# Four of a head's eight chunks turned by DMA transposes instead of TensorE, and SiLU on ScalarE in the first layer

## The chip, the cores and the metric

One core of a Trainium2 chip. TensorE (PE) multiplies and transposes, VectorE (DVE) and ScalarE (ACT) do the elementwise work, GpSimd (POOL) does small jobs and issues some DMAs, SyncE (SP) issues the other DMAs. The metric is device microseconds (us) of one execution, lower is better.

## The reference, cut to what matters

Two post-norm layers on x of 1024 tokens by 1024 columns, float32. The first is an mLSTM mixer with 8 heads of 256 output columns, the second a pooling mixer. Each branch is multiplied by silu(z). The change touches the first layer only:

```python
proj = x @ w_in                                   # 1024 x 6160
xm, z, o_pre = proj[..., :E], proj[..., E:2 * E], proj[..., 2 * E:3 * E]
xc = silu(causal_dwconv(xm, conv_w, conv_b))      # 4 taps over time
q, k = xch @ w_q * DK ** -0.5, xch @ w_k          # per head, from xc
v = xmh @ w_v                                     # per head, from xm
h = mlstm_chunkwise(q, k, v, i_pre, log_sigmoid(f_pre))   # 8 chunks of 128 tokens
hn = (h - mean) * rsqrt(var + eps) * norm_g       # per token and head
hb = sigmoid(o_pre) * hn + skip * xc
branch = (hb * silu(z)) @ w_out
x = layer_norm(alpha * x + branch)
```

## The kernel before, in words

Every float32 product is made of three passes with operands split into a high and a low part (hi*hi, hi*lo, lo*hi): ScalarE rounds the high part, VectorE subtracts it for the low part, and TensorE runs the passes (`split`, lines 2917 to 2919). The big matrix products use a seven-product scheme (Strassen's): a head's columns of `w_in` come in three pairs, x, z and o of that head (`X_OF`, `Z_OF`, `O_OF`), each pair is seven products (numbers 1 to 7), and a product is twelve 128x512 matmuls. `PRODUCTS_A` gives their order; in it the products of one pair interleave with those of the next. Here X1 means product 1 of the pair x, and so on. A ring of four (`RING_A`) holds the rounded weights, so `in_high` (ACT, L1199) and `in_low` (DVE, L1936) of a product can run only when the product four places earlier is done.

Between products TensorE does the head's own work. The eight chunks of head h - 1 run while the products of head h run: chunk 0 after X1, 1 after O4 of the head before, 2 after X2, 3 after O3, 4 after X6, 5 after X7, 6 after X5 and 7 after Z1. A chunk is `outputs` (L3091 to L3101) and then `scores` of the next chunk (L3073, L3076). `outputs` waits for `chunk_low`, that is for `low_s` on VectorE (L2045). The chunk's result goes from PSUM to `num` on ScalarE (`take_num`, L1344), where time lies on partitions and the 256 columns of the head lie along the row.

The rest of the layer wants columns on partitions. So the normalised `num` (`norm_head`, ACT, L1349, for chunks 0 to 3 and then 4 to 7) is turned by TensorE: `turn` (L3112) makes four 128x128 transposes into a PSUM bank. A head has four turns, m = 0 to 3: chunks 0 to 3 for columns 0 to 127 (m = 0, after chunk 6) and for 128 to 255 (m = 1, after chunk 7), then chunks 4 to 7 in the same way (m = 2 after Z6, m = 3 after Z7). VectorE takes each turned bank in `y_turned` (L2111), adds the skip term in `y_finish` (L2117), makes the differences that the next product needs (`h_difference`, L2127), and SP stores them (`store_h`, L801).

SiLU of z and of the convolution is made of tanh: ScalarE takes tanh (`tanh_z` L1245, `tanh_conv` L1270) and VectorE multiplies by (1 + tanh) (`gate_out_z` L1980, four of 512 columns in a head; `gate_conv` L1998, two of 1024). The factors of one half go into `cols` once, in `scale_columns`. tanh, exp and the copies use one table of ScalarE's functions, so in the loop over heads no table is loaded.

Each engine's order is written out by hand: `first_half(h)`, `second_half(h)`, `next_head(h)` for ScalarE and VectorE, a plain list before the first head and `first_layer_out` behind the last. Every engine works strictly in its order and waits at semaphores. SP's order over a head is two halves of the weights of pair z (`load_in`), `load_qkv`, the halves of pair o, `load_rows`, and the stores.

The second layer and the product with `w_out` (from about 700 us on) are not touched.

## Time and profile before

| | |
|---|---|
| median of 3 runs | 1388.83 us (1388.03 to 1390.25) |
| the profiled execution's own time | 1386.92 us |
| its span, first to last instruction | 1385.1 us |
| mean granted TensorE clock | 0.999 |
| TensorE, VectorE, ScalarE, GpSimd busy | 99%, 82%, 55%, 11% |

The span is what the trace holds; the execution's own time adds 1.8 us around it. Times below are from the start of the span. PEld is the load of a matmul's stationary operand, which overlaps the matmul before it.

### The profile page before, as it was taken

Reading aid. Unit: us, or ns where it says so; the run is one execution under the profiler, and the core shown is the slowest. Engines: PE = TensorE matmul, PEld = TensorE weight load, DVE = VectorE, ACT = ScalarE, POOL = GpSimd, SP = SyncE. Lnnn points to the kernel's source line nnn. Section 1 sums busy time; section 2 is a strip of 40 time slices with the busy share of each in tenths; the row PEclk is TensorE's granted clock in tenths of the full one; section 3 lists DMA queues with packets and bytes.
Section 4 is the critical chain, followed back from the end, with each engine's and each line's share of the span. In section 5 each row is a group of like instructions: output and inputs, shape, how many; then the busy total and the mean of one; then the engine's idle time right before and its main releaser. Section 6 shows DMA issues by size and latency. Waiting matters only on the chain.

```text
span 1385.1 us, 19027 instructions
## 1 busy us (share of the span) xinstructions
PE 1373.4 (99%) x6602; PEld 1151.3 (83%) x6602; DVE 1136.5 (82%) x1858; ACT 755.0 (55%) x1319; POOL 148.0 (11%) x246
## 2 busy tenths in 40 slices
PE   9999999999999999999999999999999999999997
PEld 7888888888888888888888888888888888888886
DVE  7989899898998989899864546796877878789876
ACT  5775766657576674757733436564333334336340
POOL 1002011010201101010000001101111111100021
PEclk9999999999999999999999999999999999999999
DMA  6115344262533426245497767434656556699651
GB/s 235 49 39 145 96 122 114 74 182 54 139 98 110 127 76 175 62 138 189 140 332 236 228 187 224 136 120 106 170 155 168 157 139 161 175 298 335 203 197 77
DMA packets 103809, 213.44 MB, mean 154 GB/s; under 512 B 11010, under 2 KB 27906, under 8 KB 102562
## 3 DMA queue, kind: packets, MB, share of 16 engines
q1 hardware_dynamic: 90914, 178.66, 38.5%
q0 software_dynamic: 12800, 33.56, 12.6%
q8 instruction: 53, 0.87, 0.3%
q14 instruction: 42, 0.34, 0.1%
HBM read 170.11 MB, written 75.63 MB: 177 GB/s over the span
## 4 chain that ended last, share of the span: by engine, by line
PE 95%; DVE 3%; ACT 1%; issue 0%; DMA 0%; POOL 0%; DVEq 0%; SPq 0%; ACTq 0%; POOLq 0%
PE wide L2917 21%; PE wide L2919 20%; PE wide L2918 20%; PE ps_state L2919 3%; PE ps_state L2918 3%; PE ps_state L2917 3%; PE ps_inter L2918 2%; PE ps_inter L2917 2%; PE ps_inter L2919 2%; PE ps_intra L3096 2%; PE ps_intra L2917 2%; PE ps_s L2917 2%; PE ps_intra L2919 2%; PE ps_s L2918 2%; PE ps_s L2919 2%; PE ps_intra L2918 2%
## 5 line engine op out<-in xcount | busy, mean ns | idle before, releaser
L2918 PE MATMUL wide<-xa,inb 128*128 128x512 f32 x576 | 224.6, 390 | 0.0
L2917 PE MATMUL wide<-xb,inb 128*128 128x512 f32 x472 | 189.4, 401 | 0.8 <-DVE inb L1936 0.8
L2919 PE MATMUL wide<-xb,inb 128*128 128x512 f32 x472 | 184.3, 390 | 0.0
L2918 PEld LDWEIGHTS wide<-xa,inb 128*128 128x128 f32 x576 | 108.4, 188 | 20.3
L2918 PE MATMUL wide<-xa,blk 128*128 128x512 f32 x320 | 124.5, 389 | 0.0
L2919 PEld LDWEIGHTS wide<-xb,inb 128*128 128x128 f32 x472 | 88.6, 188 | 19.1
L2917 PEld LDWEIGHTS wide<-xb,inb 128*128 128x128 f32 x472 | 88.8, 188 | 18.0 <-DVE inb L1936 1.1
L2917 PE MATMUL wide<-xb,blk 128*128 128x512 f32 x256 | 99.7, 389 | 0.0
L2919 PE MATMUL wide<-xb,blk 128*128 128x512 f32 x256 | 99.6, 389 | 0.0
L1853 ACT ACTIVATE wy<-wy_raw 128x1024 fp32r<-128x1024 f32 x56 | 59.4, 1062 | 61.1 <-DMA wy_raw<-y_block 60.8
L2917 PE MATMUL wide<-xa,inb 128*128 128x512 f32 x208 | 83.3, 401 | 0.6 <-DVE inb L1936 0.6
L2919 PE MATMUL wide<-xa,inb 128*128 128x512 f32 x208 | 81.3, 391 | 0.0
L2556 DVE TENSOR_TENSOR mw<-mw_raw,mw 128x1024 fp32r<-128x1024 f32 x53 | 63.1, 1220 | 21.4 <-ACT mw L1705 21.3
L2918 PEld LDWEIGHTS wide<-xa,blk 128*128 128x128 f32 x320 | 60.1, 188 | 12.5
L2801 DVE TENSOR_TENSOR wy<-wy_raw,wy 128x1024 fp32r<-128x1024 f32 x56 | 66.0, 1219 | 5.2 <-ACT wy L1853 4.9
L1717 ACT ACTIVATE blk<-a_raw 128x512 fp32r<-128x512 f32 x64 | 40.1, 627 | 44.4 <-PE wide L2919 20.5
L1989 DVE SCALAR_TENSOR_TENSOR xx<-xx,cols 128x1024 f32<-128x1024 f32 x48 | 61.4, 1280 | 0.7
L2588 DVE TENSOR_TENSOR blk<-a_raw,blk 128x512 fp32r<-128x512 f32 x64 | 43.9, 686 | 17.4 <-ACT blk L1717 17.2
L1705 ACT ACTIVATE mw<-mw_raw 128x1024 fp32r<-128x1024 f32 x53 | 53.8, 1054 | 7.8 <-DMA mw_raw<-h_block 7.8
L2917 PEld LDWEIGHTS wide<-xb,blk 128*128 128x128 f32 x256 | 48.1, 188 | 10.1 <-issue 0.2
L2919 PEld LDWEIGHTS wide<-xb,blk 128*128 128x128 f32 x256 | 48.1, 188 | 9.9
L1700 ACT ACTIVATE stage<-wide 128x512 f32<-128x512 f32 x24 | 14.2, 596 | 74.4 <-PE wide L2919 74.2
(438 smaller groups left out, 3902.5 us busy)
## 6 DMA issues: line engine op xcount, KB each, us to landing
in_raw<-in_w_in SPq DMA_DIRECT2D x45, 512.0 KB, 4.1
wy_raw<-y_block SPq DMA_DIRECT2D x56, 256.0 KB, 4.3
mw_raw<-h_block SPq DMA_DIRECT2D x53, 256.0 KB, 3.2
m_sum<-in_w_out POOLq DMA_DIRECT2D x48, 256.0 KB, 4.3
h_block<-f_buf SPq DMA_DIRECT2D x48, 256.0 KB, 3.1
w_sum<-in_pool_w_out POOLq DMA_DIRECT2D x48, 256.0 KB, 4.3
a_raw<-in_pool_w_z SPq DMA_DIRECT2D x16, 512.0 KB, 4.1
a_raw<-folded SPq DMA_DIRECT2D x16, 512.0 KB, 4.7
```

What stands on the lines that cost most here:

```text
L1700: act.activation(dst[:, s % STAGES, :], spare_banks[spare_bank(("F", s))], ACT.Copy).then_inc(fold_taken, 1)
L1705: act.activation(hi, raw, ACT.Copy).then_inc(mw_hi, 1)
L1717: act.activation(blk_hi_at(i), block_raw(i), ACT.Copy).then_inc(blk_hi, 1)
L1853: act.activation(hi, raw, ACT.Copy).then_inc(wy_hi, 1)
L1989: ins = dve.scalar_tensor_tensor(out=xc_at(h, j), in0=xm_at(h, j, i), scalar=cols[:, at:at + 1], in1=xc_at(h, j), op0=ALU.mult, op1=ALU.add)
L2556: dve.tensor_tensor(lo, raw, hi.bitcast(F32), ALU.subtract).then_inc(mw_lo, 1)
L2588: dve.tensor_tensor(blk_lo_at(i), block_raw(i), blk_hi_at(i).bitcast(F32), ALU.subtract).then_inc(blk_lo, 1)
L2801: dve.tensor_tensor(lo, raw, hi.bitcast(F32), ALU.subtract).then_inc(wy_lo, 1)
L2917: pe.matmul(dst, a[0], b[0], start=first, stop=False, skip_group_check=more)
L2918: pe.matmul(dst, a[0], b[1], start=False, stop=False, skip_group_check=more)
L2919: return pe.matmul(dst, a[1], b[0], start=False, stop=last, skip_group_check=more)
L3096: mm = pe.matmul(ps_intra[:, 0:DV + 1], qw[:, tile(c)], state[:, :], start=False, stop=True)
```

## The change

- Turns m = 0 and m = 1 of heads 0 to 6 leave TensorE. ScalarE's `part_turn` copies the normalised chunks 0 to 3 of `num` as 16-bit halves (low halves, then high halves) into `apart`, two copies of 128x1024. SP's `move_turned` issues two DMA transposes of 128x1024 16-bit elements (256 KB each) into `turned_halves`. ScalarE's `join_turn` puts the halves together again in `joined`, two more copies of 128x1024. `y_turned` 0 and 1 read `joined` in SBUF. Turns 2 and 3 stay on TensorE (`turn_late`), as do all four of the last head.
- `apart` and `joined` lie where `qT` and `kT` lie, `turned_halves` where the first half of `num` lies; so `part_turn` waits for the head's last `scores`.
- `tanh_z` and `tanh_conv` become `silu_z` and `silu_conv`, in place, with ScalarE's Silu; `gate_out_z` and `gate_conv` are gone, and `scale_columns` makes one step instead of three. Silu's table is loaded before the first `silu_z` of a head, and exp's again by `preload_act_table(ACT.Exp)` after the last.
- The lists of ScalarE and VectorE are laid out anew in `first_half` and `second_half`, in part in `next_head` and ahead of the first head; SP loads the second half of pair o earlier.

```diff
+                turned_halves = sA("turned_halves", [P, 2 * NC * (DV + 1)], U16, whole)
...
+                apart = sA("apart", [P, 2, S], U16, whole)
+            with ExitStack() as whole:
+                joined = sA("joined", [P, 2, HALF], F32, whole)
...
+        def turned_at(part):
+            return turned_halves[:, part * S:(part + 1) * S].rearrange("p (n t) -> p n t", t=P)
...
+            def move_turned(h):
+                sp.wait_ge(h_apart, h + 1)
+                for part in range(2):
+                    sp.dma_start_transpose(turned_at(part), apart[:, part, :]).then_inc(h_moved, 16)
...
             for h in range(1, HEADS):
                 load_in(3 * h + 1, 0)
                 load_in(3 * h + 1, 1)
+                move_turned(h - 1)
                 load_qkv(h)
                 load_in(3 * h + 2, 0)
+                load_in(3 * h + 2, 1)
                 load_rows(h)
-                store_h(h - 1, 1, 2)
-                load_in(3 * h + 2, 1)
-                store_h(h - 1, 5, 3, 7)
+                store_h(h - 1, 1, 2, 5, 3, 7)
                 if h < HEADS - 1:
                     load_in(3 * h + 3, 0)
...
-            def tanh_z(h, n):
-                ready, value, (j, m) = ((in_c11, 3 * h + 2, (0, 0)), (in_c22, 3 * h + 2, (1, 1)), (in_c21, 3 * h + 2, (1, 0)),
-                                        (in_c12, 3 * h + 2, (0, 1)))[n]
-                act.wait_ge(ready, value)
-                if n >= 2:
-                    act.wait_ge(z_gated, 4 * h + n - 1)
-                elif n and h:
-                    act.wait_ge(*h_stored(h - 1, 5))
-                elif h:
-                    act.wait_ge(z_gated, 4 * h - 1)
-                dst = o_buf[:, 0, half(1)] if n % 2 else z_gate[:, :]
-                act.activation(dst, z_buf[:, j, half(m)], ACT.Tanh, scale=0.5).then_inc(z_tanh, 1)
+            def silu_z(h, n):
+                ready, (j, m) = ((in_c11, (0, 0)), (in_c22, (1, 1)), (in_c21, (1, 0)), (in_c12, (0, 1)))[n]
+                act.wait_ge(ready, 3 * h + 2)
+                act.activation(z_buf[:, j, half(m)], z_buf[:, j, half(m)], ACT.Silu).then_inc(z_made[n // 2], 1)
...
-            def tanh_conv(h, j):
+            def silu_conv(h, j):
                 act.wait_ge(conv_ready, 2 * h + 2 - j)
+                act.activation(xc_at(h, j), xc_at(h, j), ACT.Silu).then_inc(xc_ready, 1)
+            def high_xc(h, j):
+                act.wait_ge(xc_ready, 2 * h + 2 - j)
                 if h:
-                    act.wait_ge(turn_full, 4 * h)
+                    act.wait_ge(turn_full, 2 * h)
                 else:
                     act.wait_ge(in_lo, AT_A[1, QUARTER + 3] + 1)
-                act.activation(conv_t[:, j, :], xc_at(h, j), ACT.Tanh).then_inc(conv_tanh, 1)
-            def high_xc(h, j):
-                act.wait_ge(xc_ready, 2 * h + 2 - j)
                 act.activation(xc_hi[:, j, :], xc_at(h, j), ACT.Copy).then_inc(xc_high, 1)
...
             def high_xm(h, n):
-                act.wait_ge(conv_ready, 2 * h + 2)
-                if h == 0:
+                for made in (in_c11, in_c12, in_c21, in_c22):
+                    act.wait_ge(made, 3 * h + 1)
+                if h:
+                    act.wait_ge(turn_taken, 4 * h)
+                else:
...
+            def part_turn(h, part):
+                act.wait_ge(hn_ready, 2 * h + 1)
+                act.wait_ge(s_full, NC * (h + 1))
+                ins = act.activation(apart[:, part, :].rearrange("p (c d) -> p c d", d=DV),
+                                     num[:, 0:4, 0:DV].bitcast(U16).rearrange("p c (d b) -> p c d b", b=2)[:, :, :, part], ACT.Copy)
+                if part:
+                    ins.then_inc(h_apart, 1)
+            def join_turn(h, part):
+                act.wait_ge(h_moved, 32 * (h + 1))
+                ins = act.activation(joined[:, :, :].bitcast(U16).rearrange("p j (c t b) -> p c j t b", t=P, b=2)[:, :, :, :, part],
+                                     turned_at(part).rearrange("p (c j) t -> p c j t", j=2), ACT.Copy)
+                if part:
+                    ins.then_inc(turn_joined, 1)
...
                 take_num(h - 1, 0)
-                tanh_z(h - 1, 2)
-                tanh_z(h - 1, 3)
                 weighted_k(h - 1, 2)
...
                 take_num(h - 1, 6)
+                part_turn(h - 1, 0)
+                part_turn(h - 1, 1)
                 take_num(h - 1, 7)
                 in_high(x + 10)
                 in_high(x + 11)
-                in_high(x + 12)
                 in_snapshot(3 * h + 1, 1)
                 first_tap(h, 1)
+                in_high(x + 12)
+                norm_head(h - 1, 1)
                 in_high(x + 13)
-                high_qkv(h)
-                norm_head(h - 1, 1)
+                join_turn(h - 1, 0)
+                join_turn(h - 1, 1)
                 in_high(x + 14)
             def second_half(h):
...
                 x = AT_A[3 * h + 2, 1] - 14
                 in_high(x + 15)
                 in_snapshot(3 * h + 1, 6)
+                high_qkv(h)
                 in_upper_right(3 * h)
+                first_tap(h, 0)
+                silu_z(h, 0)
                 in_snapshot(3 * h + 1, 5)
                 in_high(x + 16)
                 in_high(x + 17)
+                silu_conv(h, 1)
+                silu_z(h, 1)
                 in_high(x + 18)
                 in_snapshot(3 * h + 2, 1)
-                first_tap(h, 0)
-                tanh_z(h, 0)
-                tanh_z(h, 1)
-                tanh_conv(h, 1)
                 in_high(x + 19)
+                high_xc(h, 1)
+                silu_z(h, 2)
                 in_high(x + 20)
+                high_xm(h, 0)
+                in_upper_right(3 * h + 1)
+                high_xm(h, 1)
+                silu_z(h, 3)
                 in_snapshot(3 * h + 2, 6)
-                in_upper_right(3 * h + 1)
-                high_xm(h, 0)
-                high_xm(h, 1)
-                tanh_conv(h, 0)
-                high_xc(h, 1)
+                silu_conv(h, 0)
+                high_xc(h, 0)
+                act.preload_act_table(ACT.Exp)
                 skip_term(h, 1)
-                high_xc(h, 0)
+                skip_term(h, 0)
                 in_high(x + 21)
...
-            tanh_z(0, 0)
+            silu_z(0, 0)
             in_high(11)
             in_high(12)
-            tanh_conv(0, 1)
-            tanh_z(0, 1)
-            tanh_conv(0, 0)
+            silu_conv(0, 1)
+            silu_z(0, 1)
+            silu_z(0, 2)
+            in_snapshot(2, 6)
+            high_xm(0, 0)
+            silu_conv(0, 0)
+            high_xm(0, 1)
+            in_copy(1, 0, 1)
+            skip_term(0, 1)
+            high_xc(0, 1)
+            high_xc(0, 0)
+            skip_term(0, 0)
             in_high(13)
-            high_xm(0, 0)
-            in_snapshot(2, 6)
-            high_xm(0, 1)
-            skip_term(0, 1)
+            silu_z(0, 3)
+            act.preload_act_table(ACT.Exp)
             in_high(14)
             decay(0, 0)
             in_snapshot(2, 5)
-            high_xc(0, 1)
-            high_xc(0, 0)
-            skip_term(0, 0)
-            in_copy(1, 0, 1)
...
-            def gate_out_z(h, n):
-                j, m = ((0, 0), (1, 1), (1, 0), (0, 1))[n]
-                dve.wait_ge(z_tanh, 4 * h + n + 1)
-                t = o_buf[:, 0, half(1)] if n % 2 else z_gate[:, :]
-                dve.scalar_tensor_tensor(out=z_buf[:, j, half(m)], in0=t, scalar=1.0, in1=z_buf[:, j, half(m)],
-                                         op0=ALU.add, op1=ALU.mult).then_inc(z_gated, 1)
...
-            def gate_conv(h, j):
-                dve.wait_ge(conv_tanh, 2 * h + 2 - j)
-                dve.scalar_tensor_tensor(out=xc_at(h, j), in0=conv_t[:, j, :], scalar=1.0, in1=xc_at(h, j),
-                                         op0=ALU.add, op1=ALU.mult).then_inc(xc_ready, 1)
...
                 at = COL_G + 2 * h + j
-                turned = (ps_inter, ps_s)[m % 2][:, :] if b is None else b
-                dve.wait_ge(turn_full, 4 * h + m + 1)
+                turned = b if b is not None else joined[:, j, :] if m < 2 else (ps_inter, ps_s)[j][:, :]
+                if m < 2 and h < HEADS - 1:
+                    dve.wait_ge(turn_joined, h + 1)
+                else:
+                    dve.wait_ge(turn_full, 2 * h + m + (1 if h == HEADS - 1 else -1))
                 dve.wait_ge(y_ready, 8 * (h + 1))
                 dve.scalar_tensor_tensor(out=o_buf[part], in0=turned, scalar=cols[:, at:at + 1], in1=o_buf[part],
                                          op0=ALU.mult, op1=ALU.mult).then_inc(turn_taken, 1)
...
-                for a, b, f in ((COL_W, COL_G, 0.5), (COL_G, COL_SKIP, 0.25), (COL_SKIP, COL_SCALE, 0.5)):
-                    step(dve.tensor_scalar(cols[:, a:b], cols[:, a:b], f, None, ALU.mult))
+                step(dve.tensor_scalar(cols[:, COL_G:COL_SKIP], cols[:, COL_G:COL_SKIP], 0.5, None, ALU.mult))
...
                 low_k(h - 1, 2)
-                gate_out_z(h - 1, 2)
-                gate_out_z(h - 1, 3)
                 in_sum(3 * h, 3)
...
                 chunk_stats(h - 1, 5)
                 low_s(h - 1, 7)
                 in_sum(3 * h + 1, 0)
-                y_turned(h - 1, 0)
+                chunk_stats(h - 1, 6)
                 in_sum(3 * h + 1, 1)
-                y_turned(h - 1, 1)
-                in_low(x + 10)
-                chunk_stats(h - 1, 6)
-                in_sum(3 * h + 1, 2)
-                in_sum(3 * h + 1, 3)
-                in_join(3 * h, 4)
                 chunk_stats(h - 1, 7)
                 scales(h - 1, 1)
+                in_low(x + 10)
+                in_join(3 * h, 4)
+                in_sum(3 * h + 1, 2)
+                norm_scale(h - 1, 1)
+                in_sum(3 * h + 1, 3)
                 in_low(x + 11)
                 in_join(3 * h + 1, 2)
-                y_finish(h - 1, 0)
-                norm_scale(h - 1, 1)
+                in_low(x + 12)
                 tap(h, 1, 1)
-                in_low(x + 12)
-                y_finish(h - 1, 1)
+                tap(h, 1, 2)
                 in_low(x + 13)
+                y_turned(h - 1, 0)
                 in_low(x + 14)
                 in_low(x + 15)
+                y_turned(h - 1, 1)
                 y_turned(h - 1, 2)
-                y_finish(h - 1, 2)
             def second_half(h):
                 x = AT_A[3 * h + 2, 1] - 14
-                tap(h, 1, 2)
                 tap(h, 1, 3)
-                in_sum(3 * h + 2, 0)
+                y_finish(h - 1, 0)
+                y_finish(h - 1, 1)
+                low_qkv(h)
                 y_turned(h - 1, 3)
                 in_join(3 * h + 1, 5)
+                in_sum(3 * h + 2, 0)
+                y_finish(h - 1, 2)
+                in_sum(3 * h + 2, 1)
                 in_low(x + 16)
                 in_low(x + 17)
-                in_sum(3 * h + 2, 1)
                 in_sum(3 * h + 2, 2)
+                in_sum(3 * h + 2, 3)
                 h_difference(h - 1, 5)
                 y_finish(h - 1, 3)
+                in_low(x + 18)
                 in_join(3 * h + 1, 4)
-                in_sum(3 * h + 2, 3)
                 h_difference(h - 1, 7)
+                in_low(x + 19)
                 h_difference(h - 1, 6)
+                h_difference(h - 1, 4)
                 tap(h, 0, 1)
-                in_low(x + 18)
-                in_low(x + 19)
                 in_low(x + 20)
                 tap(h, 0, 2)
                 tap(h, 0, 3)
-                h_difference(h - 1, 4)
-                gate_conv(h, 1)
                 low_xm(h, 0)
-                low_qkv(h)
-                gate_conv(h, 0)
                 low_xm(h, 1)
+                in_join(3 * h + 2, 2)
                 low_xc(h, 1)
                 low_xc(h, 0)
...
             tap(0, 0, 2)
+            in_low(11)
             operand_lo(17)
             tap(0, 0, 3)
-            in_low(11)
             in_low(12)
             gate_columns()
-            gate_conv(0, 1)
-            gate_conv(0, 0)
             low_xm(0, 0)
-            gate_out_z(0, 0)
             low_xm(0, 1)
             in_join(2, 2)
+            low_xc(0, 1)
+            low_xc(0, 0)
             in_join(2, 5)
             in_low(13)
...
-            def turn_head(h, m):
-                if m == 1:
+            def turn_late(h, m):
+                if m == 3:
                     pe.wait_ge(s_taken, NC * (h + 1))
-                elif m:
-                    pe.wait_ge(turn_taken, 4 * h + m - 1)
-                turn(h, m, (ps_inter, ps_s)[m % 2])
+                turn(h, m, (ps_inter, ps_s)[m - 2])
...
-                if h:
-                    if (kind, q) == (X_OF, 5):
-                        turn_head(h - 1, 0)
-                    elif (kind, q) == (Z_OF, 1):
-                        turn_head(h - 1, 1)
-                    elif (kind, q) == (Z_OF, 6):
-                        turn_head(h - 1, 2)
-                    elif (kind, q) == (Z_OF, 7):
-                        turn_head(h - 1, 3)
+                if h and (kind, q) in ((Z_OF, 6), (Z_OF, 7)):
+                    turn_late(h - 1, 2 if q == 6 else 3)
                 if (kind, q) == (O_OF, 5):
                     values(h)
```

## Rows read from the trace of the kernel before

**Rows 1.** The profile's page: busy time of TensorE, and the chain that ended last.

```profile
PE 1373.4 (99%) x6602; PEld 1151.3 (83%) x6602; DVE 1136.5 (82%) x1858; ACT 755.0 (55%) x1319; POOL 148.0 (11%) x246
...
PE 95%; DVE 3%; ACT 1%; issue 0%; DMA 0%; POOL 0%; DVEq 0%; SPq 0%; ACTq 0%; POOLq 0%
```

**Rows 2.** Busy time by stretch: start:end, length, then each engine's busy time.

```profile
110.80:192.37 81.57, 81.57 (x425) 69.74 (x423) 74.47 (x146) 53.61 (x108) 10.62 (x14) 1.00 0.42 114
...
273.90:355.42 81.52, 81.52 (x424) 69.69 (x423) 73.87 (x145) 53.53 (x108) 10.80 (x15) 1.00 0.41 111
```

**Rows 3.** The chain that ended last: the first and the last turn.

```profile
110.80 0.44 PE ps_inter L3112 x4
...
618.60 0.44 PE ps_s L3112 x4
```

**Rows 4.** TensorE in order of time from turn 0 to turn 2 of one head.

```profile
273.74 0.60 PE L3112 MATMUL ps_inter<-ident,num 128*128 128x128 f32 x4
...
276.92 0.29 PE L3091 MATMUL ps_intra<-xx_lo,sT_hi 128*128 128x258 f32 x1
...
278.07 0.47 PE L2917 MATMUL wide<-xb,inb 128*128 128x512 f32 x1
...
289.07 0.60 PE L3112 MATMUL ps_inter<-ident,num 128*128 128x128 f32 x4
```

**Rows 5.** PEld in order of time at the start of chunk 7.

```profile
276.69 0.19 PEld L3091 LDWEIGHTS ps_intra<-xx_lo,sT_hi 128*128 128x128 f32 x1
```

**Rows 6.** VectorE in order of time between the last scores and chunk 7.

```profile
273.94 0.29 DVE L2029 TENSOR_TENSOR sT<-ps_s,wgt 128x128 f32<-128x128 f32 x1
...
276.07 0.27 DVE L2045 TENSOR_TENSOR sT_lo<-sT,sT_hi 128x128 fp32r<-128x128 f32 x1
```

**Rows 7.** VectorE's groups by line in one head: count, busy, mean ns.

```profile
L1998 DVE SCALAR_TENSOR_TENSOR xx<-conv_t,xx 128x1024 f32<-128x1024 f32 x2 | 2.4, 1218 | 0.0
...
L1980 DVE SCALAR_TENSOR_TENSOR z_buf<-o_buf,z_buf 128x512 f32<-128x512 f32 x2 | 1.4, 683 | 0.0
```

**Rows 8.** ScalarE's copies of 128x1024 by line in the same head.

```profile
L1274 ACT ACTIVATE xc_hi<-xx 128x1024 fp32r<-128x1024 f32 x2 | 2.1, 1051 | 0.0
...
L1311 ACT ACTIVATE xx_lo<-xx 128x1024 fp32r<-128x1024 f32 x1 | 1.1, 1058 | 0.0
```

**Rows 9.** ScalarE in order of time after chunk 6 of that head.

```profile
274.48 0.37 ACT L1344 ACTIVATE num<-ps_intra 128x257 f32<-128x257 f32 x1
277.91 0.39 ACT L1344 ACTIVATE num<-ps_intra 128x257 f32<-128x257 f32 x1 [3.07 <-PE ps_intra L3096]
...
286.33 2.08 ACT L1349 ACTIVATE num<-num,small 128x256 f32<-128x256 f32 x4 [0.78 <-DVE small L2070]
```

**Rows 10.** ScalarE's table load in its order of time.

```profile
41.77 1.28 ACT L1379 ACT_TABLE_LOAD   x1
```

**Rows 11.** DMA issues: count, KB each, median us to landing.

```profile
in_raw<-in_w_in SPq DMA_DIRECT2D x45, 512.0 KB, 4.1
...
h_block<-f_buf SPq DMA_DIRECT2D x48, 256.0 KB, 3.1
...
in_first<-in_w_in SPq DMA_DIRECT2D x2, 512.0 KB, 11.8
```

**Rows 12.** SP's queue in order of time beside the turns.

```profile
281.82 0.33 SPq L774 DMA_DIRECT2D in_raw<-in_w_in  x1
```

**Rows 13.** Ahead of the first head, VectorE in order of time.

```profile
61.20 1.23 DVE L1904 TENSOR_TENSOR xa<-xa_raw,xb 128x1024 fp32r<-128x1024 f32 x1
62.34 1.28 DVE L1989 SCALAR_TENSOR_TENSOR xx<-xx,cols 128x1024 f32<-128x1024 f32 x1
63.53 0.68 DVE L1936 TENSOR_TENSOR inb<-inb_raw,inb 128x512 fp32r<-128x512 f32 x1
```

**Rows 14.** The same stretch on TensorE.

```profile
63.18 0.27 PE L3031 MATMUL ps_inter<-ident,qT 128*128 128x128 f32 x1
64.27 0.50 PE L2917 MATMUL wide<-xb,inb 128*128 128x512 f32 x1 [0.82 <-DVE inb L1936]
```

More of the change, by code:

```diff
@@ L32 @@
 F32R = mybir.dt.float32r
+U16 = mybir.dt.uint16
 P = 128
@@ L232 @@
 VEC_SUM, VEC_M, VEC_ROWS = 2, 14, 16
-VEC_START = 3
+VEC_START = 1
 GATES = 2 * HEADS
@@ L334, in build @@
                 xm_hi = sA("xm_hi", [P, 2, S], F32R, whole)
+            with ExitStack() as whole:
+                apart = sA("apart", [P, 2, S], U16, whole)
+            with ExitStack() as whole:
+                joined = sA("joined", [P, 2, HALF], F32, whole)
             qT = sA("qT", [P, S])
@@ L350, in build @@
             g_packed = sA("g_packed", [P, KT, 2 * HEADS])
-            z_gate = sA("z_gate", [P, HALF])
+            sA("line_z", [P, HALF])
             bias = sA("bias", [P, 1])
@@ L535, in build @@
         in_c12 = sem("in_c12")
-        z_tanh = sem("z_tanh")
-        z_gated = sem("z_gated")
+        z_made = [sem("z_made0"), sem("z_made1")]
         o_tanh = sem("o_tanh")
@@ L540, in build @@
         conv_ready = sem("conv_ready")
-        conv_tanh = sem("conv_tanh")
         xc_ready = sem("xc_ready")
@@ L578, in build @@
         hn_ready = sem("hn_ready")
-        turn_full = sem("turn_full")
+        h_apart = sem("h_apart")
+        h_moved = sem("h_moved")
+        turn_joined = sem("turn_joined")
+        turn_full, LAST_FULL = sem("turn_full"), 2 * (HEADS - 1)
         turn_taken = sem("turn_taken")
@@ L601, in build @@
         fold_taken = sem("fold_taken")
-        x0_hi = sem("x0_hi")
+        x0_hi, X0_HI = h_apart, HEADS - 1
         x0_lo = sem("x0_lo")
@@ L1476, in next_head @@
                 in_high(x + 22)
-                in_high(x + 23)
-                in_high(x + 24)
                 take_v(h, 0)
                 take_v(h, 1)
+                in_high(x + 23)
                 take_v(h, 2)
                 in_snapshot(3 * h + 2, 5)
+                in_high(x + 24)
                 decay(h, 0)
@@ L1516, in first_layer_out @@
                 tanh_o(last, 0)
-                tanh_z(last, 2)
                 decay(last, 1)
-                tanh_z(last, 3)
                 round_s(last, 1)
@@ L2295, in next_head @@
                 x = AT_A[3 * h + 2, 1] - 14
-                in_join(3 * h + 2, 2)
-                gate_out_z(h, 0)
                 low_v(h, 0)
@@ L2301, in next_head @@
                 in_low(x + 22)
-                gate_out_z(h, 1)
                 in_low(x + 23)
@@ L2323, in first_layer_out @@
                 last = HEADS - 1
-                in_join(PAIRS_A - 1, 2)
-                gate_out_z(last, 0)
                 in_join(PAIRS_A - 1, 5)
@@ L2335, in first_layer_out @@
                 low_k(last, 0)
-                gate_out_z(last, 1)
                 low_v(last, 2)
@@ L2342, in first_layer_out @@
                 low_k(last, 1)
-                gate_out_z(last, 2)
                 unit_lo(0)
                 y_factor_o(last, 0)
-                gate_out_z(last, 3)
                 low_k(last, 2)
@@ L2486, in _ @@
             in_low(15)
-            gate_out_z(0, 1)
             weighted_q(0)
@@ L2547, in first_half_lo @@
             def first_half_lo(n):
-                dve.wait_ge(x0_hi, n + 1)
+                dve.wait_ge(x0_hi, X0_HI + n + 1)
                 at = (B11, B21)[n // 4]
```

19 lines of the change are left out of this document (9 added, 10 removed).

## The prediction

> **What bounds the kernel now.** I read the page first, then the busy time by stretch, the chain that ended last, and last each engine in order of time through one head. The page says that TensorE is busy 99% of the span and makes 95% of the chain; VectorE has 3%, ScalarE 1% [rows 1]. An average could hide stages with other limits, so the next question goes to the stage that is changed: in it a head takes 81.5 us and TensorE is busy for all of it, with VectorE at 74 and ScalarE at 53.5 us [rows 2]. The granted clock is 1.00, the 2.4 GHz level, in each such stretch, so it has nothing to give back. TensorE never waits in the loop over heads: a microsecond taken from its list there is a microsecond of the end, and one that VectorE or ScalarE saves is worth nothing, except as room. The reader is to see in the chain that the turns are part of it: each of the 28 turns of heads 0 to 6 stands there with 0.44 us, the first and the last of them in [rows 3].
>
> **What leaves TensorE.** Turns m = 0 and m = 1 of seven heads, 14 turns x 0.44 us = 6.2 us [rows 3]. The start times agree: turn 0 begins at 273.74 and chunk 7 at 276.92 with one product between [rows 4]; the four products from 278.07 to 289.07 take 2.75 us each, so 3.18 - 2.75 = 0.43 us is the turn. Nothing else on TensorE changes.
>
> **What may be lost again at chunk 7.** Chunk 7 waits for `low_s` of VectorE. From the last scores VectorE works without a gap from 273.94 until that subtraction ends at 276.07 + 0.27 = 276.34 [rows 6], and that part of its list is not changed. TensorE loaded the first operand of chunk 7 at 276.69 [rows 5]; with turn 0 gone it will want to at 276.25. So it waits some 0.1 us in each head. Bounds: nothing, if the handoff hides in the load of operands, and 0.2 us if the signal is slow. I take 0.1 x 7 = 0.7 us.
>
> **What is won ahead of the first head.** TensorE's transposes of the gate columns end about 63.3 and its next product starts at 64.27, after 0.82 us idle, released by `in_low` [rows 14]. That subtraction started at 63.53, behind a 1.23 us subtraction and a 1.28 us convolution tap [rows 13]. The new list puts it ahead of both, so it ends near 61.8, if ScalarE's rounding of the same block is there; Silu's table load (1.28 us) [rows 10] now stands before that rounding, which still ends near 61. I take 0.8 us; bounds 0 and 0.8.
>
> **What ScalarE and VectorE get.** Per head ScalarE gets four copies of 128x1024, for which the nearest row is 1.05 us [rows 8], and two table loads of 1.28 us [rows 10]: 4.2 + 2.6 = 6.8 us, so 53.5 becomes 60.3 of 80.6 us. Silu takes the place of tanh one for one. No row has 16-bit elements in every second place; the bounds are 1.05 us and twice that, if such steps halve the rate, and I take 1.05, since a copy that writes runs of 256 with gaps costs 1.06 us, as a whole row does [rows 8]. VectorE loses two `gate_conv` of 1.22 us and four `gate_out_z` of 0.68 us [rows 7], 5.1 us: 74 becomes 69. Neither becomes the bound by its sum; what matters is the place in the order.
>
> **Where the DMA transposes must fit.** This is the one new wait that can reach TensorE, so I laid the new lists on the clock of the head of [rows 4], with turn 0 and turn 1 taken out (0.88 us). `take_num` of chunk 6 ends at 274.85 [rows 9]; two copies later, at 276.9, SP is free to issue the transposes; it stands there already, for its next issue of before comes at 281.82 after a wait, apart from the head's q/k/v weights. Ends of products on TensorE: X4 279.9, Z2 282.7, X3 285.4, Z6 288.2, Z7 291.4, Z5 294.6, O1 297.3. ScalarE comes to `join_turn` only after the second `norm_head` (2.08 us [rows 9]), which now waits behind the rounding for Z7, whose sum VectorE can make only after X4's end: its list then gives 282.5. Add 0.6 rounding, 2.1 norm and 0.6 rounding: the join starts at 285.7 and ends at 287.8. What is queued behind it: ScalarE's `in_high` for O1 and Z4 and the snapshot of Z6, and on VectorE `y_turned` 0 and all after it up to the join of Z5, 8.0 us of work (two roundings, three `y_turned`, a tap, two `y_finish`, `low_qkv`, another `y_turned`, the join). That ends at 295.8, and Z4 wants its bank at 297.3. So 1.5 us are spare on VectorE; on ScalarE, Z5 wants the snapshot of Z6 at 291.8 and gets it near 289.4, so there it is 2.4. The transposes have from 276.9 to 287.2, some 10.3 us.
>
> The trace has no transposing DMA. Nearest rows: 256 KB from SBUF land in 3.1 us [rows 11], two in a row in 6.5 with the 0.33 us of an issue [rows 12]. The slowest transfers of the trace, 512 KB in 11.8 us while all inputs load [rows 11], would make 23.6. I take the near row, as size and source are alike: 6.5 us, hidden with 3.8 us to spare. SP also holds the q/k/v weights and the first half of pair o behind the transposes; if the queue is held for all 6.5 us, the weights of O1 are issued near 283.5 in place of 281.82 [rows 12] and land 4.1 us later, at 287.6, when ScalarE asks for them.
>
> On the transposes the Trainium skill says two things. Its page "Advanced Engine Details and Errata", section "X-Bar Transpose (TRN2)", has them about as fast as regular DMAs, which would leave the sum as it is. Its page "VectorE: DVE Perf Modes", section "The three transpose paths", gives 1309 ns for one 128x128 block by DMA and advises TensorE where PSUM will do; by that, as an estimate, 16 blocks one after another are 21 us. No row here decides between them; the second is the third rival below.
>
> **The sum.** 6.2 - 0.7 + 0.8 = 6.3 us. The profiled execution took 1386.92 us, 1.8 us of it outside the span; it would take 1380.6. It lies 1.9 us under the median of the runs, so the median comes to 1388.83 - 6.3 = 1382.5. Own range: from 1381.7 (no loss at chunk 7) to 1384.5 (0.2 us lost there in each head and nothing won ahead of the first).
>
> **Rivals.**
> 1. *The gain is given back by lists that are too tight.* If 16-bit steps cost double, part and join take 4.2 us more in a head. ScalarE has gaps in this stretch (3.07 us before `take_num` of chunk 7 [rows 9]) and 1.5 us are spare behind, but the DMA starts 2.1 us later and the join ends 2.1 us later still; some 0.5 to 0.9 us of a head would reach TensorE, 3.5 to 6.3 us in all: 1386 to 1389, about 1388. For it: VectorE is at 69 of 80.6 us and every new wait stops a full queue. Against it: the two layouts of [rows 8] cost the same.
> 2. *The transposes land late.* The wait moves from nowhere to `join_turn`, and TensorE stops before Z4 or Z5. It begins to cost at 10.3 us after the issue and outweighs the gain at 11.2, since 0.9 us a head is all there is. At twice the plain transfers, 12.7 us, 2.4 us are lost seven times, 16.8 - 1.0 for what waited already: near 1398. For it: the same engines carry weights, sums and stores at 0.41 of their time [rows 2], and they go in bursts.
> 3. *The transposes go block after block.* Two transfers as slow as the slowest rows, 23.6 us, land 13.3 us late in each head: 93 us, near 1475.
> 4. *The turns that are taken out do not shorten a head*, because VectorE at chunk 7 sets the pace. The part of the gain that can go so is turn 0's, 3.1 us; turn 1 lies behind the wait. That leaves 1385.6, and so even this is a gain.
>
> **How the numbers follow.** Forecast 0.60 and rival 4 0.04, both faster. Rival 1 0.14, which is no change by the bound used here: 0.2% or 2.8 us is about what a measurement of this kernel can tell. Rival 2 0.17 and rival 3 0.05, slower. So faster 0.64, same 0.14, slower 0.22. The range runs from 1381.5 to 1398: it leaves out rival 3, about half of rival 2 and a few cases under the forecast.
>
> **What would show it.** Right: in the profile after, a head takes 80.7 us with TensorE busy throughout; the chain shows two turns of 0.44 us in a head, not four; ScalarE's idle time before `join_turn`, put down to the transposes, is nothing; TensorE's idle before the first product after 63 us is gone. Step by step: `part_turn` and `join_turn` near 1.05 us, the transposes landing within 7 us, a wait of 0.1 us at L3091 for VectorE. Wrong: idle time of ScalarE at `join_turn` above 1.5 us and TensorE idle at L2917 to L2919 in pairs z and o with VectorE's or ScalarE's name on it; more than two table loads in a head; or TensorE's busy time falling by 6 us while the span does not.

## The result

| | median of the runs | lowest to highest | profiled execution | span |
|---|---|---|---|---|
| before, these runs | 1389.54 us (4) | 1388.03 to 1393.43 | 1386.92 us | 1385.1 us |
| after, these runs | 1380.14 us (4) | 1379.71 to 1380.47 | 1379.71 us | 1377.9 us |

The ratio is 0.9928, 95% interval 0.9907 to 0.9949: the changed kernel is faster, by more than was forecast. 1380.14 lies 2.4 us under the forecast of 1382.5 and 1.4 us under the low end of the range. In later rounds the ratio was 0.9942 (0.9929 to 0.9955), which is 6.2 to 9.9 us; the forecast gain of 6.3 lies at the edge of that interval. The profiled executions stand 7.2 us apart, the medians 9.4. That difference between two ways of comparing the same two kernels is what the experiments have to explain.

The page of the changed kernel (busy time of each engine; the chain that ended last) answers to [rows 1]:

```profile
PE 1366.5 (99%) x6546; PEld 1143.8 (83%) x6546; DVE 1099.3 (80%) x1808; ACT 809.0 (59%) x1363; POOL 149.3 (11%) x246
...
PE 96%; ACT 1%; DVE 1%; issue 1%; DMA 0%; POOL 0%; DVEq 0%; SPq 0%; ACTq 0%; POOLq 0%
```

TensorE is still the chain. It has 56 matmuls and 6.9 us less, VectorE has 37 us less and ScalarE 54 us more. Busy time by stretch, from turn 2 of one head to turn 2 of the next, answers to [rows 2] (start:end, length, then PE, PEld, DVE, ACT and POOL, the granted clock, DMA share, GB/s):

```profile
124.64:205.38 80.74, 80.74 (x416) 68.83 (x415) 69.83 (x140) 60.99 (x114) 10.11 (x14) 1.00 0.44 118
205.38:286.05 80.67, 80.67 (x416) 68.69 (x415) 69.73 (x140) 60.71 (x114) 10.66 (x14) 1.00 0.46 118
286.05:366.76 80.71, 80.71 (x417) 68.84 (x415) 69.78 (x140) 60.52 (x113) 11.22 (x15) 1.00 0.46 121
```

A head takes 80.7 us in place of 81.5, and TensorE is busy for all of it; VectorE is at 69.8 and ScalarE at 60.7, as forecast (69 and 60.3). In the chain a head now has two turns ([rows 3] had the first and the last of four):

```profile
205.38 0.44 PE ps_inter L3123 x4
...
208.59 0.44 PE ps_s L3123 x4
```

The new work, by line: ScalarE's two copies, the DMA and SP's queue in the head whose turn 2 is at 286.05 (the first three lines give the duration in ns, least, median and most; the fourth the time from a transpose's issue to its landing):

```profile
L1370 ACT ACTIVATE apart<-num x14: 1044/1048/1049, 111.0 to 596.4; 128x1024 uint16<-128x1024 uint16 x14
...
L1378 ACT ACTIVATE joined<-turned_halves x14: 1334/1358/1372, 121.8 to 607.5; 128x1024 uint16<-128x1024 uint16 x14
...
L813 SPq DMA_TRANSPOSE turned_halves<-apart x14: 1238/1323/2090, 113.0 to 598.7; - x14
...
DMA to landing us min/median/max: 3.1/3.8/6.2
```

```profile
274.44 2.63 SPq L813 DMA_TRANSPOSE turned_halves<-apart x2
277.12 0.58 SPq L799 DMA_DIRECT2D qkv_raw<-in_w_qkv  x1
280.21 8.02 SPq L785 DMA_DIRECT2D in_raw<-in_w_in  x2
288.32 0.39 SPq L806 DMA_DIRECT2D m_bc<-m_rows  x1
```

ScalarE in order of time, the same head, and VectorE's first instructions behind the join:

```profile
280.76 2.06 ACT L1362 ACTIVATE num<-num,small 128x256 f32<-128x256 f32 x4
282.72 0.62 ACT L1216 ACTIVATE inb<-sum_t 128x512 fp32r<-128x512 f32 x1
283.25 2.58 ACT L1378 ACTIVATE joined<-turned_halves 128x1024 uint16<-128x1024 uint16 x2
```

```profile
285.87 0.75 DVE L2138 SCALAR_TENSOR_TENSOR o_buf<-joined,cols,o_buf 128x512 f32<-128x512 f32 x1 [0.64 <-ACT joined L1378]
...
293.26 0.68 DVE L2009 TENSOR_TENSOR z_buf<-wide,z_buf 128x512 f32<-128x512 f32 x1
293.86 0.68 DVE L1995 TENSOR_TENSOR sum_t<-in_raw 128x512 f32<-128x512 f32 x1
```

The join starts at 283.25 with no idle time ahead of it (forecast: 285.7 on before's clock, which is 283.4 here): the transposes were there. It takes 2.6 us for the pair of copies, 0.5 us more than forecast, and VectorE waits 0.64 us for it. Ahead of the first head, TensorE's first product after 63 us no longer waits for VectorE (0.82 us idle in [rows 14]):

```profile
63.22 0.27 PE L3042 MATMUL ps_inter<-ident,qT 128*128 128x128 f32 x1
63.24 0.48 PE L2928 MATMUL wide<-xb,inb 128*128 128x512 f32 x1
...
77.72 0.47 PE L2928 MATMUL ps_inter<-xc_hi,qkv 128*128 128x512 f32 x1 [0.26 <-DVE qkv L2065]
```

### The profile page after: what moved, and what is told of

It is laid out like the page before. It is cut to its first block, busy times and chain, and to the rows that moved or that the text cites. A ratio compares the mean times of both kernels' runs of the same rounds, so it can differ in the third digit from the quotient of the medians.

```text
span 1377.9 us, 18947 instructions
## 1 busy us (share of the span) xinstructions
PE 1366.5 (99%) x6546; PEld 1143.8 (83%) x6546; DVE 1099.3 (80%) x1808; ACT 809.0 (59%) x1363; POOL 149.3 (11%) x246
## 4 chain that ended last, share of the span: by engine, by line
PE 96%; ACT 1%; DVE 1%; issue 1%; DMA 0%; POOL 0%; DVEq 0%; SPq 0%; ACTq 0%; POOLq 0%
PE wide L2928 21%; PE wide L2930 21%; PE wide L2929 21%; PE ps_state L2929 3%; PE ps_state L2930 3%; PE ps_state L2928 3%; PE ps_inter L2928 2%; PE ps_inter L2929 2%; PE ps_inter L2930 2%; PE ps_intra L3107 2%; PE ps_intra L2928 2%; PE ps_s L2928 2%; PE ps_intra L2930 2%; PE ps_s L2929 2%; PE ps_intra L2929 2%; PE ps_s L2930 2%
```

## The experiments

Two theories on the 2.4 us. **Theory 1**: before's median lies above its profiled execution because its lists are so tight that some executions stop TensorE; the change takes that away too. **Theory 2**: the spread belongs to the runs shown and not to the kernel. A third question is how much room the transposes have.

**The kernel before, unchanged** (null_before), and **the changed kernel, unchanged** (after_again).

> The kernel before, unchanged, in five more rounds on one chip. Theory 1 (the 1.9 us between before's profiled execution and its median belong to the kernel: its tight lists on VectorE stop TensorE in some executions): the runs again spread over 3 us or more, with a median of 1388 to 1390. Theory 2 (that spread came from the runs shown and not from the kernel): the runs lie within 1 us of each other, near 1387. The ratio to before is 1 under both.

> The changed kernel, unchanged, in the same rounds. Both theories: a median of 1380.1 and a spread under 1 us. Theory 1 has it 8 to 9.5 us under before's median in these rounds (ratio 0.9932 to 0.9942), theory 2 has it 7 us under (ratio 0.9950).

Measured: null_before 1389.34 us (11 runs, 1387.31 to 1391.88), before in the same rounds 1388.62 (23 runs, 1387.33 to 1391.93), ratio 1.0006. The changed kernel 1380.74 (5 runs, 1379.34 to 1381.90). So theory 2 falls: before's spread comes again in other rounds. Before's profiled execution of 1386.92 was among its shortest. The changed kernel missed what both theories gave it: its runs spread over 2.6 us, not under 1, and its median in these rounds is 1.4 us above its lowest run, beside before's 1.3 to 2.0. So the change takes away less of the spread than theory 1 says.

**All turns back on TensorE** (turns_back), SiLU and the new lists kept:

```diff
-                move_turned(h - 1)
...
-                part_turn(h - 1, 0)
-                part_turn(h - 1, 1)
...
-                join_turn(h - 1, 0)
-                join_turn(h - 1, 1)
...
-                if h and (kind, q) in ((Z_OF, 6), (Z_OF, 7)):
-                    turn_late(h - 1, 2 if q == 6 else 3)
+                if h:
+                    if (kind, q) == (X_OF, 5):
+                        turn_head(h - 1, 0)
...
```

> The changed kernel with all four turns of heads 0 to 6 on TensorE again, so without part, move and join; x*sigmoid(x) on ScalarE and the new lists stay. TensorE has 14 turns of 0.44 us more than in the changed kernel: 1380.1 + 6.2 = 1386.3 us under both theories, if no wait at the turns is new. Against before in the same rounds theory 1 says 2 to 3.5 us faster (ratio 0.9975 to 0.9986), since VectorE has been relieved and before's spread goes; theory 2 says the same time within 1 us (ratio 0.9993 to 1.0007). In the trace both have a head of 81.5 us (80.67 + 0.88).

Measured: 1386.76 us, 11 runs, ten of them from 1386.57 to 1387.19 and one at 1388.55; ratio 0.9984 (0.9976 to 0.9993). That is 1.9 us under before, just short of theory 1's 2 to 3.5; theory 2's "same" begins where the interval ends. What differs from before here is SiLU on ScalarE and the new lists together; no run parts the two. The DMA turns are then worth 1386.76 - 1380.74 = 6.0 us between the medians, as the 14 turns of 0.44 us say (6.2). With ten of 11 runs within 0.62 us, beside 2.6 us over the changed kernel's five in the same rounds, what spread the changed kernel has is not from the lists or SiLU; what it is from was not found. In the trace a head takes 81.6 us, not 81.5. From turn 2 to turn 3 it is 3.27 us, in before 3.20, as turn 2 now waits for the bank that `y_turned` 0 frees later (weight loads of PE; total, times, longest):

```profile
PEld ps_inter L3115 <- DVE o_buf L2130: 1.9, 7, 0.3
```

**Where an execution of before loses time.** Two more profiled executions of it:

> The kernel before, unchanged: one more profiled execution, to see where an execution above 1387.5 us loses its time. Theory 1: wherever a head is longer than 81.6 us, VectorE's sum of pair o's weights waited for its load, or a step behind that sum did. Rival: the longer heads stop at other places.

> The kernel before, unchanged, yet another profiled execution. Theory 1: a head longer than 81.6 us shows VectorE waiting for the load of pair o's weights at its first sum. Rival: the longer heads stop at other places.

They took 1387.42 and 1388.34 us. Laid beside the execution of 1386.92 instruction by instruction, TensorE runs 0.5 us behind it at the end in the first and 1.42 in the second. The second, and null_before (1388.33), lose it at the same two places of the same head: 0.4 us at 543 and 0.56 us at 560. VectorE in order of time in that head, first in the execution of 1387.42, then in that of 1388.34:

```profile
534.33 1.35 DVE L1936 TENSOR_TENSOR inb<-in_raw,inb 128x512 fp32r<-128x512 f32 x2
...
539.67 0.69 DVE L1959 TENSOR_TENSOR sum_t<-in_raw 128x512 f32<-128x512 f32 x1
```

```profile
534.19 2.19 DVE L1936 TENSOR_TENSOR inb<-in_raw,inb 128x512 fp32r<-128x512 f32 x2
...
541.29 0.69 DVE L1959 TENSOR_TENSOR sum_t<-in_raw 128x512 f32<-128x512 f32 x1 [1.02 <-DMA in_raw<-in_w_in]
```

SP's queue and TensorE in the execution of 1388.34:

```profile
536.45 0.33 SPq L774 DMA_DIRECT2D in_raw<-in_w_in  x1
```

```profile
543.39 0.47 PE L2917 MATMUL wide<-xb,inb 128*128 128x512 f32 x1 [0.21 <-DVE z_buf L1973]
560.37 0.39 PE L2917 MATMUL ps_state<-qkv,xm_hi 128*128 128x256 f32 x1 [0.34 <-DVE qkv L2014]
```

Read it from the top. Two rounding remainders take 2.19 us in place of 1.35. They free the buffer, so SP issues the second half of pair o's weights at 536.45 (535.76 in the other execution). It lands 4.8 us later, and VectorE's first sum of these weights stands still for 1.02 us with `y_turned` 3 and the join of Z5 queued behind it. TensorE stops for z_buf and then for the low half of v's input. By its start times it is 0.95 us later behind both. In null_before the two remainders take as long (2.18 us), and the sum waits 1.03 us. These are two executions; 38 of the 59 runs of before are longer than the longest that has a trace (1388.34), and what they stop at was not seen.

**That sum alone moved, in before** (sum_later):

```diff
-                in_sum(3 * h + 2, 0)
                 y_turned(h - 1, 3)
                 in_join(3 * h + 1, 5)
+                in_sum(3 * h + 2, 0)
```

> The kernel before with one step moved: in each head VectorE makes the first sum of pair o's weights (which needs the second half of those weights) after the fourth turn's output and the join of Z5, as the changed kernel does, in place of ahead of them. In before's trace the second half is issued at 535.43 and that sum starts 3.9 us later, while such a load lands in 4.1 us (median); in the second trace of before the load was issued late, the sum waited 1.03 us and TensorE lost 0.98 us behind it. Theory 1 (before's slower executions come from this wait): the median falls from 1388.6 to about 1387.2 and the spread to under 1 us, ratio near 0.999. Rival A (the slower executions have other causes): the same median and spread as before. Rival B (the sum is then too late for its own product): slower than before by 0.5 us a head or more, 1392 or above.

> The kernel before with the first sum of pair o's weights behind the join of Z5, one more profiled execution. If it lies near 1387 us, each head takes 81.5 us; if above 1388, theory 1 is short of a second place, and the trace shows which.

Measured: 1387.20 us, 11 runs from 1386.81, against 1389.01 for before (17 runs); ratio 0.9990 (0.9980 to 1.0001), an interval that still holds no change at all. The median is the one that theory 1 gave, the spread is not: seven runs lie within 0.55 us, four between 1388.5 and 1392.05. The two traces say more than the median, since both had the same long remainders in the same head (2.18 and 2.19 us). The second one (1387.04 us):

```profile
534.18 2.19 DVE L1936 TENSOR_TENSOR inb<-in_raw,inb 128x512 fp32r<-128x512 f32 x2
...
541.19 0.69 DVE L1973 TENSOR_TENSOR z_buf<-wide,z_buf 128x512 f32<-128x512 f32 x1 [0.26 <-ACT z_buf L1216]
541.80 0.68 DVE L1959 TENSOR_TENSOR sum_t<-in_raw 128x512 f32<-128x512 f32 x1
```

The join of Z5 runs ahead at 541.19 (542.56 in the execution of 1388.34), the sum finds its weights there, and TensorE loses nothing in that head, in either trace. So one such wait costs 0.95 us, and one moved line takes it away: shown in two executions with the line and two without it. How much of before's median this wait makes is not shown. What the four longer runs do was not caught in a profile, and stays open.

**SP's old order in the changed kernel** (old_sp):

```diff
                 load_in(3 * h + 2, 0)
-                load_in(3 * h + 2, 1)
                 load_rows(h)
-                store_h(h - 1, 1, 2, 5, 3, 7)
+                store_h(h - 1, 1, 2)
+                load_in(3 * h + 2, 1)
+                store_h(h - 1, 5, 3, 7)
```

> The changed kernel with SyncE's old order: the second half of pair o's weights behind the decay rows and the first two stores of the head before, as in before. In the changed kernel's trace the second half is issued at 287.9 and its first reader starts at 293.86, 6.0 us later; the two stores are done issuing at 291.9, so the load would be issued there and land at about 296.0, 2.1 us late. Theory 1 (this load's room is what keeps the changed kernel steady): 0.5 to 2 us lost in each of seven heads, 1384 to 1394 us. Rival (VectorE's room behind the sum, 80.7 - 69.8 us a head, takes it up): the same as the changed kernel within 1 us, about 1380.5.

Measured: 1410.60 us (1405.34 to 1415.62), 30 us more than the changed kernel and far outside both forecasts. SP's queue and VectorE in one head:

```profile
212.90 0.92 SPq L818 DMA_DIRECT2D h_block<-f_buf  x2
213.93 0.41 SPq L785 DMA_DIRECT2D in_raw<-in_w_in  x1
```

```profile
220.14 0.69 DVE L1996 TENSOR_TENSOR sum_t<-in_raw 128x512 f32<-128x512 f32 x1 [4.27 <-DMA in_raw<-in_w_in]
```

TensorE behind it, and its busy time and granted clock (1.00, then 0.50) ahead of the stop and 1.3 us after its end:

```profile
222.69 0.69 PE L2929 MATMUL wide<-xa,inb 128*128 128x512 f32 x1 [3.04 <-DVE inb L1973]
```

```profile
207.00:219.00 12.00, 12.00 (x58) 9.95 (x57) 8.25 (x11) 9.76 (x14) 2.72 (x3) 1.00 0.65 176
224.00:226.00 2.00, 2.00 (x6) 1.58 (x5) 2.00 (x4) 1.40 (x2) 0.00 (x0) 0.50 0.53 96
```

The load waits on the queue for two stores whose `y_finish` the change has moved back. It is issued at 213.93, lands 6.2 us later and not 4.1, and VectorE waits 4.27 us. TensorE stops at this place in each of the seven heads, for 2.1 to 3.0 us; VectorE's idle time, 10.9 us a head, does not take it up, since all that follows in pair o hangs on this sum. That forecast stopped at the lateness. Behind four of the seven stops there is a second price: the granted clock falls to the lower of its two levels (1.2 GHz), matmuls of 128x512 start 0.43 us apart in place of 0.23, and over the 4 us after the stop the mean is 0.57 to 0.66. Behind the other three it stays at 1.00. As an estimate, a mean granted clock of 0.993 over this execution, beside 0.998 in the changed kernel's, is some 7 us of its 27 us.

**The transposes issued later** (late_x4, late_z2), by one more wait on SP (as shown for late_x4, after X4; `AT_A[3 * (h + 1) + 1, 2]` for late_z2, after Z2):

```diff
             def move_turned(h):
                 sp.wait_ge(h_apart, h + 1)
+                sp.wait_ge(in_prod, AT_A[3 * (h + 1), 4] + 1)
```

> The changed kernel with SyncE issuing the transposes of a head only after TensorE's product X4, about 3.2 us later than in the changed kernel (277.7 in the head where it was 274.44). With the issue moved to 286.27 the join started 6.1 us after the issue and 3.43 us late, and TensorE lost 2.1 us in a head: so 1.3 us of lateness cost nothing there. Theory 3 (the transposes are hidden by 1.5 us on ScalarE, and some 1.3 us more behind the join): here the join starts 0.5 to 1.5 us late, TensorE loses at most 0.3 us in a head, 1380.5 to 1382.5. Rival (every late microsecond reaches TensorE): 1 us or more in a head, 1387 or above.

> The changed kernel with one more wait: SyncE issues the two transposes of a head only once TensorE has made the product Z2 of pair z, about 280.3 us in the head whose join started at 283.25, in place of 274.4. This moves the issue back by about 5.9 us. Transposes landed 1.5 us ahead of the join in that head. Theory 3 (they are hidden with 1.5 us to spare there, and 1.5 us more on VectorE behind): the join starts 4.4 us late, TensorE loses about 2.9 us in each of seven heads, 20 us in all, near 1400. Rival (the lists behind the join have more room than I counted): the join starts late and TensorE loses under 1 us in a head, at most 1387.

Measured: late_x4 1383.01 us (4 runs, 1382.19 to 1384.32), 2.3 us over the changed kernel, 0.3 us in a head, and half a microsecond above theory 3's range; late_z2 1395.44 (6 runs, 1394.96 to 1401.48), 14.7 us over it, 2.1 us in a head, where theory 3 gave 2.9 and its rival under 1. ScalarE in one head of late_z2, then TensorE behind it:

```profile
292.37 2.58 ACT L1379 ACTIVATE joined<-turned_halves 128x1024 uint16<-128x1024 uint16 x2 [3.43 <-DMA turned_halves<-apart]
```

```profile
296.56 0.47 PE L2929 MATMUL wide<-xb,inb 128*128 128x512 f32 x1 [1.29 <-ACT z_buf L1234]
303.20 0.47 PE L2929 MATMUL wide<-xb,inb 128*128 128x512 f32 x1 [0.92 <-DVE z_buf L2010]
```

In this head of late_z2 the transposes were issued at 286.27, the join came 6.1 us later, 3.43 us late, and TensorE stopped for 2.2 us of it. In the other heads the join waits 1.8 to 3.0 us, and then ScalarE waits again, 0.5 to 1.3 us, for the first half of pair o's weights, which stands behind the transposes on SP's queue. In six of the seven heads ScalarE's waits exceed TensorE's stops by 1.2 to 1.3 us, so some 1.3 us were spare, near the 1.5 of the forecast.

In late_x4 both places come up. ScalarE in two heads of its profiled execution (the longest of the four, 1384.32), then TensorE behind them:

```profile
367.74 2.57 ACT L1379 ACTIVATE joined<-turned_halves 128x1024 uint16<-128x1024 uint16 x2 [1.86 <-DMA turned_halves<-apart]
...
451.67 1.16 ACT L1217 ACTIVATE inb<-in_raw 128x512 fp32r<-128x512 f32 x2 [1.55 <-DMA in_raw<-in_w_in]
```

```profile
378.57 0.47 PE L2929 MATMUL wide<-xb,inb 128*128 128x512 f32 x1 [0.82 <-DVE z_buf L2010]
...
459.89 0.47 PE L2929 MATMUL wide<-xb,inb 128*128 128x512 f32 x1 [0.46 <-DVE z_buf L2010]
```

In three heads the join waits 1.7 to 1.9 us for the transposes and TensorE stops for 0.7 to 0.8; in one the weights behind them come 1.55 us late and it stops for 0.46; in the other three ScalarE waits under 0.9 us at either place and TensorE does not stop behind it (one of them has a stop of 0.59 us some 45 us later, at a rounding remainder of VectorE's; whether it belongs to this is not shown). So theory 3 nearly held in size, with 1.0 to 1.1 us spare, and in place for most of the loss; what it lacked is the queue behind the transposes, which runs late too.

**The wait at chunk 7** (low_s_first):

```diff
-                chunk_stats(h - 1, 5)
                 low_s(h - 1, 7)
+                chunk_stats(h - 1, 5)
```

> The changed kernel with VectorE's rounding remainder for chunk 7 ahead of the statistics of chunk 5. The changed kernel's trace has TensorE waiting for that remainder in five heads, 1.0 us in all, and the statistics ahead of it take 0.34 us from start to start. If the term of 0.7 us in the sum was this wait, it goes from the trace, a head takes 80.6 us in place of 80.7, and the whole 0.5 to 1 us less: about 1380. Rival (ScalarE's rounding ahead of it is what comes last): no change in the heads.

Measured: 1380.79 us (6 runs, 1379.49 to 1384.46), the changed kernel's 1380.74 again. The waits of TensorE's weight loads, first in the changed kernel, then here:

```profile
PEld ps_intra L3102 <- DVE sT_lo L2069: 1.0, 5, 0.3
```

```profile
PEld ps_intra L3102 <- DVE sT_lo L2069: 0.2, 1, 0.2
```

The wait goes as planned, and six heads still take 80.69 us each on average (80.73 in the changed kernel's first profile, 80.65 in after_again, which has 1.1 us of this wait). In all three traces the first matmul of chunk 7 starts 0.23 us after the one before it in every head, with this wait or without it. So the wait lay beside matmuls that were still running and was not on the path. That was the rival's outcome for another reason than the rival's.

**The changed kernel's own spread** (after_c):

> The changed kernel, unchanged: one more profiled execution. Where it lies above 1379.7 us: theory 1 says a head longer than 80.7 us stops at the join of the transposed halves or at a load of pair o behind the transposes on SyncE's queue; rival, that it stops where before's does.

It took 1380.09 us. Beside after_again TensorE falls behind in steps of 0.1 to 0.3 us spread over all heads, and no wait stands out: neither answer is shown.

## Why the prediction came out as it did

**Right: the mechanism and most of the sum.** Fourteen turns at 0.44 us are off the path: 6.2 forecast, 6.0 measured between turns_back and the changed kernel. `part_turn` took 1.05 us as [rows 8] said. From its issue to a join that waited for it, a pair of transposes took 4.5 to 6.1 us in late_z2 and 5.5 to 7.2 in late_x4 (6.5 forecast); the join began where it was put; 1.0 to 1.3 us were spare behind it (1.5 forecast). Rival 2, transposes late, is what late_z2 makes by hand; it cost 1395.4 there, but with a lateness of its own, so that it lies near the 1398 worked out is luck. Rival 3, block after block, is out: one transfer of eight 128x128 blocks landed in 3.8 us (median). By the 1309 ns a block that the Trainium skill gives in "VectorE: DVE Perf Modes", section "The three transpose paths", eight of them one after another would be an estimated 10.5 us. The Trainium skill's page "Advanced Engine Details and Errata", section "X-Bar Transpose (TRN2)", is the one that this trace bears out: 3.8 us beside 3.1 for a plain transfer of the same size in before [rows 11]. Rival 1's doubled copies did not come: the join's were 1.35 us, 0.3 over the row, and hidden. Rival 4 is out as well, since two turns fewer did shorten each head.

**Wrong, first: the new lists and SiLU were given no value.** The forecast holds that a microsecond "that VectorE or ScalarE saves is worth nothing, except as room", and its last step is "It lies 1.9 us under the median of the runs, so the median comes to 1388.83 - 6.3". That carries before's gap between a good execution and the median over to the changed kernel, as if it were a constant of the measurement. It was time of the kernel. turns_back, with the new lists and SiLU but all turns on TensorE, is 1.9 us faster than before by the medians, while the forecast's only gain outside the turns, ahead of the first head, is 0.8. Over 59 runs of before the median is 1388.8 and the lowest 1386.8; ten runs of the changed kernel have 1380.4 and 1379.3, so a gap of 2.0 us has become 1.1. null_before and null_before_d show one wait of 0.95 us in it, sum_later and sum_later_b that the order of VectorE's list decides whether it comes, and the change contains that very reordering. What the rest of the gap is made of stays open.

**Wrong, second: the term of 0.7 us lost at chunk 7.** The wait was there, 1.0 us in five heads, and cost nothing, as low_s_first shows. Its lower bound, 0, was the value. The term ahead of the first head was forecast at 0.8 us won: `in_low` ended at 61.72 (61.8 forecast), the first product came 1.03 us earlier, a new wait of 0.26 us followed at 77.72, and about 0.65 us were left when the first turn 2 began (124.64 for 126.17, less two turns of 0.44).

With these the sum nearly closes. In the rounds in which all three kernels ran, 1388.62 - 1386.76 = 1.9 us for the lists and SiLU (0.8 forecast) and 1386.76 - 1380.74 = 6.0 for the DMA turns (6.2 - 0.7 = 5.5 forecast) make 7.9 in place of 6.3. That is 1.6 of the 2.4 us by which the forecast was too high. The other 0.8 are which runs were drawn: the first four of the changed kernel have a median of 1380.14, the later five 1380.74, and before's 1388.83 became 1388.62. The intervals are 1.2 us wide to either side for the first difference and 1.8 for the whole, so this is a reading of medians and not a sum to the tenth. The profiles vary as much: the first turn of the last head starts at 681.41 in before's first profile, one of its shortest executions, and at 674.49 to 675.47 in three of the changed kernel, 5.9 to 6.9 us earlier. One bound of the recorded range does not follow from its own terms: 0.2 us lost in each head and nothing won give 1388.83 - 4.8 = 1384.0, not 1384.5.

**Right without being costed: SP's order.** The forecast weighed only what stands behind the transposes on the queue. That the second half of pair o's weights goes ahead of the first two stores had no price in it. old_sp puts it at 30 us: with the stores' inputs moved back, the old order would have turned this gain into a loss of 1.6% against before.

## What to carry to other kernels

A gap between the median of the runs and a good profiled execution is time of the kernel until shown otherwise: look for the load whose first reader stands within its landing time of the issue, and ask whether the change moves that reader. When a list is laid out anew, give every queue that issues for it a price as well; a step moved back on one engine holds whatever stands behind its store. And a wait shown for weight loads is on the path only if the matmuls start later too.

## What the runs showed of the hardware

- A DMA transpose of 128x1024 16-bit values from SBUF to SBUF landed in 3.1 to 6.2 us (median 3.8, the changed kernel's first trace), and its issue held SP's queue 1.24 to 2.09 us, against 0.33 us for an ordinary issue [rows 12].
- ScalarE's 16-bit copies of 128x1024 took 1.05 us when the writes were contiguous and the reads every second half-word, 1.35 us when the writes were every second half-word.
- Six heads of the changed kernel's trace have one VectorE instruction each that takes longer, most often a rounding remainder of 1.59 us where the others of its kind take 0.68; before's has such ones at other places. Why was not tried.
- In old_sp TensorE stopped for 2.1 to 3.0 us in each of seven heads, and the granted clock fell to 0.50 behind four of these stops, not behind the stops of 2.13, 2.31 and 2.79 us.
